# A two-block model with expert layers: scatter and gather moved inside an expert pair, and expert weights loaded in longer pieces

### What does this kernel compute?

```python
def hierarchical_moe(...):                      # first block
    for g in range(N_GROUPS):
        gu = jnp.einsum('td,edf->tef', t, w_gate_up[g])
        a, b = gu[..., :EXPERT_FF], gu[..., EXPERT_FF:]
        act = jax.nn.silu(a) * b * gate[:, g, :, None]
        y = y + jnp.einsum('tef,efd->td', act, w_down[g])

def expert_choice_ffn(xn, w_router, w_gate, w_up, w_down):   # second block, twice
    cap = EC_CAPACITY * S // N_EXPERTS
    aff = jax.nn.softmax(xn @ w_router, axis=-1)
    g, idx = lax.top_k(aff.swapaxes(1, 2), cap)
    xs = xn[bidx, idx]
    hid = jax.nn.silu(jnp.einsum('becd,edf->becf', xs, w_gate)) * jnp.einsum('becd,edf->becf', xs, w_up)
    y = jnp.einsum('becf,efd->becd', hid, w_down) * g[..., None]
    return jnp.zeros_like(xn).at[bidx, idx].add(y)
```

### Which lines change?

In the second block the scatter of a pair is taken out of the end of the pair. Its first half stands in the next pair after the gate and up products of the first expert, and its second half after that expert's turn; it goes through three banks (6, 7, 5). The gather for the next pair is cut in two, ahead of and behind the second expert's turn. VectorE's adds move accordingly. The last pair's scatter stands behind the loop.

All expert weights are loaded so that one partition takes consecutive rows of a matrix: 16 KB pieces for all but the first block's down (8 KB); before they were of 4 KB, and of 2 KB for the first block's gate and up. To match, the operands that meet them are read or written with a stride: the turned tokens and hidden rows, the normalised rows, the gains and the router's weights. The gains are loaded by more and smaller DMAs.

```diff
+        def by_rows(x):
+            return x.rearrange("p (h j q) -> p h q j", h=2, j=K // 2)
...
-        w_gu1 = a["w_gate_up"][0].rearrange("g e (k p) f -> p (g e) k f", p=P)
-        w_dn1 = a["w_down"][0].rearrange("g e (c p) d -> p (g e c) d", p=P)
+        w_gu1 = a["w_gate_up"][0].rearrange("g e (p k) f -> p (g e) k f", p=P)
+        w_dn1 = a["w_down"][0].rearrange("g e (p c) d -> p (g e) c d", p=P)
...
-        w_gate2, w_up2, w_down2 = (a[n].rearrange("l e (k p) f -> p (l e) k f", p=P)
+        w_gate2, w_up2, w_down2 = (a[n].rearrange("l e (h p j) f -> p (l e) h j f", h=2, p=P)
...
-                sp.dma_start(krows[s], w[:, i, part * (K // 2):(part + 1) * (K // 2), :]).then_inc(landed2[s], 16)
+                sp.dma_start(krows[s], w[:, i, part]).then_inc(landed2[s], 16)
...
-                pool.dma_start(all_cols[:, 33 * i:33 * i + 27], a["gains"][i]).then_inc(gains_in.sem, 16)
+                for c0, c1 in ((0, 2 * K), (3 * K, 27)):
+                    pool.dma_start(all_cols[:, 33 * i + c0:33 * i + c1], a["gains"][i][:, c0:c1])\
+                        .then_inc(gains_in.sem, 16)
+                for b, half in itertools.product(range(4), range(2)):
+                    c0 = 33 * i + 2 * K + 4 * half
+                    pool.dma_start(all_cols[32 * b:32 * b + 32, c0:c0 + 4],
+                                   a["gains"][i][:, 2 * K + 4 * half + b].rearrange("(q j) -> q j", j=K // 2),
+                                   allow_slow_non_contiguous=True).then_inc(gains_in.sem, 16)
...
-                    mm = pe.transpose(bank[2][:, c * P:(c + 1) * P], hid[:, c * P:(c + 1) * P], ident)
+                    mm = pe.transpose(bank[2][:, c * P:(c + 1) * P], hid[:, c::chunks], ident)
...
-            def scatter(X, it):
+            def scatter(X, it, gs=range(2 * T)):
...
-                for g in range(2 * T):
-                    if g >= 2:
-                        pe.wait_ge(X["added"].sem, X["added"].at(it * 8 + g - 1))
+                for g in gs:
+                    if g >= 3:
+                        pe.wait_ge(X["added"].sem, X["added"].at(it * 8 + g - 2))
...
-                    pe.matmul(bank[6 + g % 2][:, :], selgT[:, t * P:(t + 1) * P], ys[:, half * 512:(half + 1) * 512],
-                              start=True, stop=True).then_inc(X["scat"].sem, 1)
+                    pe.matmul(bank[SCATTER2[g % 3]][:, :], selgT[:, t * P:(t + 1) * P],
+                              ys[:, half * 512:(half + 1) * 512], start=True, stop=True).then_inc(X["scat"].sem, 1)
...
-                        mm = pe.transpose(bank[half][:, c * P:(c + 1) * P], xg[q][:, k * P:(k + 1) * P], ident)
+                        mm = pe.transpose(bank[half][:, c * P:(c + 1) * P], xg[q][:, k::K], ident)
...
                         for which in range(2):
+                            if which and not j and not first:
+                                pe.wait_ge(X["selgT_ok"].sem, X["selgT_ok"].at(it))
...
+                        if not j and not first:
+                            scatter(X, it - 1, range(T))
                         if j and not last:
-                            gather(X, it + 1)
+                            gather(X, it + 1, 0)
                         turn_hidden(X, it * 2 + j, 4)
                         if j:
                             turn_gates(X, it)
+                        if not j and not first:
+                            scatter(X, it - 1, range(T, 2 * T))
+                        if j and not last:
+                            gather(X, it + 1, 1)
                         pe.wait_ge(X["hT_ok"].sem, X["hT_ok"].at(it * 2 + (j + 1)))
+                        if j and not first:
+                            pe.wait_ge(X["added"].sem, X["added"].at(it * 8))
...
-                    scatter(X, it)
...
-                    pair2(pair, False)
-                pair2(NE2 // 2 - 1, True)
+                pair2(0, first=True)
+                with pe.Fori(1, NE2 // 2 - 1) as pair:
+                    pair2(pair)
+                pair2(NE2 // 2 - 1, last=True)
+                scatter(ex2, l * (NE2 // 2) + (NE2 // 2 - 1))
...
-                        v.tensor_scalar(xn[:, t, :], h[:, t, :], rstd[:, t:t + 1], None, ALU.mult)\
+                        v.tensor_scalar(by_rows(xn[:, t, :]), h[:, t, :], rstd[:, t:t + 1], None, ALU.mult)\
```

More of the change, by code:

```diff
@@ L1 @@
+import itertools
 from contextlib import ExitStack
@@ L457, in build @@
         PER_SLOT2 = 1 + NE2
+        SCATTER2 = (6, 7, 5)
         @block.sync
@@ L476, in load @@
                 else:
-                    sp.dma_start(ring[:, s * SLOT_COLS:(s + 1) * SLOT_COLS].rearrange("p (c d) -> p c d", d=D),
-                                 w_dn1[:, bass.ds((e4 * 4 + e) * 2, 4)]).then_inc(landed1[s], 16)
+                    sp.dma_start(ring[:, s * SLOT_COLS:(s + 1) * SLOT_COLS].rearrange("p (j c d) -> p j c d", j=2, d=D),
+                                 w_dn1[:, bass.ds(e4 * 4 + e, 2)]).then_inc(landed1[s], 16)
             sp.wait_ge(proj1.sem, len(PROJ1))
@@ L684, in _ @@
                 pool.nop(nofuse=True)
-                pool.dma_start(router2_w, a["w_router_2"][l].rearrange("(k p) e -> p k e", p=P))\
+                pool.dma_start(split(area(13264, K * NE2), h=2).rearrange("p h (j e) -> p h j e", j=K // 2),
+                               a["w_router_2"][l].rearrange("(h p j) e -> p h j e", h=2, p=P))\
                     .then_inc(rt2_in.sem, 16)
@@ L773, in wide, with gather @@
                 return mm
-            def gather(X, it):
+            def gather(X, it, part=None):
                 pe.wait_ge(X["sel"].sem, X["sel"].at(it + 1))
-                for c in range(K):
+                for c in range(K) if part is None else range(4 * part, 4 * part + 4):
                     mm = product(bank[c // 4][:, c % 4 * P:c % 4 * P + P],
                                  [(xn[:, t, c * P:(c + 1) * P], sel[:, t, :]) for t in range(T)])
-                mm.then_inc(X["gath"].sem, 1)
+                if part != 0:
+                    mm.then_inc(X["gath"].sem, 1)
             def turn_hidden(X, n, chunks):
@@ L928, in pair1 @@
                 for c in range(2):
-                    mm = pe.transpose(bank[3][:, c * P:(c + 1) * P], hid[:, c * P:(c + 1) * P], ident)
+                    mm = pe.transpose(bank[3][:, c * P:(c + 1) * P], hid[:, c:2 * P:2], ident)
                 mm.then_inc(X["hT"].sem, 1)
@@ L1054, in _, with pair2 @@
                 places(NE2, cum2_mm)
-                def pair2(pair, last):
+                def pair2(pair, first=False, last=False):
                     X = ex2
@@ L1080, in pair2 @@
                                 .then_inc(X["dn"].sem, 1)
-                    scatter(X, it)
                 gather(ex2, l * (NE2 // 2))
-                with pe.Fori(0, NE2 // 2 - 1) as pair:
-                    pair2(pair, False)
-                pair2(NE2 // 2 - 1, True)
+                pair2(0, first=True)
[3 more added lines that the diff above has]
+                scatter(ex2, l * (NE2 // 2) + (NE2 // 2 - 1))
         @block.scalar
@@ L1433, in first_pair, with add_rows, expert_pair @@
                 take_tokens(X, it, gain)
-            def expert_pair(X, it, e, gain, last):
+            def add_rows(X, it):
+                for g in range(2 * T):
+                    t, half = divmod(g, 2)
+                    v.wait_ge(X["scat"].sem, X["scat"].at(it * 8 + g + 1))
+                    hs = h[:, t, half * 512:(half + 1) * 512]
+                    v.tensor_tensor(hs, hs, bank[SCATTER2[g % 3]][:, :], ALU.add).then_inc(X["added"].sem, 1)
+            def expert_pair(X, it, e, gain, first=False, last=False):
                 v.wait_ge(X["sel"].sem, X["sel"].at(it + 1))
@@ L1441, in expert_pair @@
                     choose(X, it + 1, e + 2)
-                for n in (it * 2, it * 2 + 1):
+                for j in range(2):
+                    n = it * 2 + j
                     v.wait_ge(X["gu"].sem, (n + 1) * 4)
@@ L1445, in expert_pair @@
                     v.tensor_tensor(hid, silu, bank[3][:, :], ALU.mult).then_inc(X["hid"].sem, 1)
+                    if not j and not first:
+                        add_rows(X, it - 1)
                 if not last:
                     take_tokens(X, it + 1, gain)
[L1448 to L1452, removed]
             def expert_round(X, it0, pairs, gain):
                 first_pair(X, it0, gain)
-                with v.Fori(0, pairs - 1) as pair:
-                    expert_pair(X, it0 + pair, pair * 2, gain, False)
-                expert_pair(X, it0 + (pairs - 1), 2 * (pairs - 1), gain, True)
+                expert_pair(X, it0, 0, gain, first=True)
+                with v.Fori(1, pairs - 1) as pair:
+                    expert_pair(X, it0 + pair, pair * 2, gain)
+                expert_pair(X, it0 + (pairs - 1), 2 * (pairs - 1), gain, last=True)
+                add_rows(X, it0 + (pairs - 1))
             def list1(it, e2, q):
@@ L1719, in _ @@
```

(2 more changed lines are left out.)

### What did one profiled run look like?

How to read it: one execution, slowest core, us unless ns; L and a number is a source line. 1 busy time by engine, 2 the same in 40 slices (tenths; PEclk the granted TensorE clock), 3 DMA queues, 4 the chain that set the end, 5 groups by cost and what they waited for, 6 DMA issues and landing times.

```text
span 2417.2 us, 24657 instructions
## 1 busy us (share of the span) xinstructions
PE 2121.4 (88%) x9256; PEld 1024.4 (42%) x9256; DVE 627.0 (26%) x1280; ACT 425.9 (18%) x888; POOL 91.2 (4%) x121
## 2 busy tenths in 40 slices
PE   7997968777199998699999999899989699999996
PEld 3445433333144665353333333345764333344332
DVE  2215421110524453311111111143551311111112
ACT  0023011111121353100111111211551111111111
POOL 1000001110000000000000000000000000000000
PEclk9999979898699999899999999999999899999998
DMA  9022059999711100269999999512010499999995
GB/s 332 0 95 74 33 183 397 393 384 333 290 51 70 51 9 9 92 275 407 409 410 409 409 410 408 198 68 85 1 16 6 171 408 409 410 410 409 410 409 222
DMA packets 175374, 578.15 MB, mean 239 GB/s; under 512 B 7824, under 2 KB 11984, under 8 KB 174912
## 3 DMA queue, kind: packets, MB, share of 16 engines
q1 hardware_dynamic: 165040, 547.64, 58.1%
q0 software_dynamic: 9168, 25.30, 3.7%
q10 hardware_dynamic: 1088, 4.19, 0.4%
HBM read 572.91 MB, written 12.58 MB: 242 GB/s over the span
## 4 chain that ended last, share of the span: by engine, by line
PE 60%; issue 25%; DMA 8%; DVE 4%; ACT 2%; SPq 1%; DVEq 0%; ACTq 0%; POOLq 0%; POOL 0%
PE bank L699 29%; PE bank L770 14%; DMA ring<-in_w_gate_up 6%; PE bank L736 4%; PE bank L763 3%; PE bank L803 3%; PE bank L742 2%; PE bank L725 2%; PE bank L714 1%; DMA ring<-in_w_in 1%; PE bank L828 0%; SPq L477 0%; DVE h L1706 0%; ACT arena L1148 0%; ACT probs L1129 0%
## 5 line engine op out<-in xcount | busy, mean ns | idle before, releaser
L770 PE MATMUL bank<-ring,arena 128*64 128x512 f32 x3072 | 669.8, 594 | 18.1 <-ACT arena L1148 15.0
L770 PEld LDWEIGHTS bank<-ring,arena 128*64 128x64 f32 x3072 | 216.7, 137 | 447.6 <-issue 424.9
L763 PE MATMUL bank<-ring,arena 128*64 128x512 f32 x768 | 186.9, 640 | 55.3 <-DMA ring<-in_w_gate_up 43.8
L699 PE MATMUL bank<-xT_or_o,ring 128*128 128x512 f32 (+1 forms) x528 | 231.5, 593 | 0.0
L699 PE MATMUL bank<-arena 128*128 128x128 f32 (+4 forms) x1228 | 174.1, 300 | 5.4 <-DVE arena L1421 4.7
L699 PEld LDWEIGHTS bank<-arena 128*128 128x128 f32 (+1 forms) x1228 | 151.0, 198 | 46.6 <-issue 42.5
L1445 DVE TENSOR_TENSOR arena<-arena,bank 128x512 f32<-128x512 f32 x32 | 22.0, 688 | 547.9 <-PE bank L770 547.9
L699 PE MATMUL bank<-ring,arena 128*128 128x512 f32 x352 | 154.5, 601 | 3.5 <-issue 3.5
L699 PEld LDWEIGHTS bank<-xT_or_o,ring 128*128 128x128 f32 (+1 forms) x528 | 97.3, 185 | 130.1 <-issue 127.9
L699 PE MATMUL bank<-arena,probs 128*128 128x128 f32 x1040 | 145.8, 279 | 0.6 <-ACT probs L1141 0.6
L803 PE MATMUL bank<-arena 128*128 128x512 f32 x256 | 122.7, 617 | 22.2 <-ACT arena L1194 22.2
(11 more groups left out here) (269 smaller groups left out, 1429.9 us busy)
## 6 DMA issues: line engine op xcount, KB each, us to landing
ring<-in_w_down SPq DMA_DIRECT2D x80, 2048.0 KB, 15.1
ring<-in_w_gate SPq DMA_DIRECT2D x64, 2048.0 KB, 10.6
ring<-in_w_up SPq DMA_DIRECT2D x64, 2048.0 KB, 14.2
ring<-in_w_gate_up SPq DMA_DIRECT2D x32, 2048.0 KB, 21.3
ring<-in_w_in SPq DMA_DIRECT2D x8, 2048.0 KB, 19.8
ring<-in_w_out SPq DMA_DIRECT2D x6, 2048.0 KB, 20.0
arena<-rows_y ACTq DMA_DIRECT2D x4, 1024.0 KB, 13.4
tables<-in_second_const POOLq DMA_DIRECT2D x3, 1328.0 KB, 9.7
```

The lines of the kernel that those rows point to most:

```text
L699: mm = pe.matmul(o, lhs, rhs, start=(i == 0), stop=(i == len(pairs) - 1))
L763: mm = pe.matmul(o[C * n:C * n + C, :], lhs, rhs, start=(i == 0), stop=(i == len(pairs) - 1))
L770: mm = pe.matmul(o[C * half:C * half + C, :], lhs[k], krows[s0 + part][:, k - 4 * part, half * 512:(half + 1) * 512], start=(k == 0), stop ...
```

### How fast was the old version?

| what | value |
|---|---|
| time, median of 3 (lowest, highest) | 2416.69 us (2412.33, 2421.26) |
| profiled execution: its own time, span | 2418.93 us, 2417.2 us |
| mean granted TensorE clock | 0.956 |
| TensorE busy | 2121.4 us (88%) |
| VectorE, ScalarE busy | 627.0 us, 425.9 us |
| HBM read, mean over the span | 572.91 MB, 242 GB/s with what is written |
| second block, a down piece of 2048 KB, issue to landing | 15.1 us |
| first block, a gate and up piece of 2048 KB, issue to landing | 21.3 us |

### What happened to the run time?

Run time went down by 2.8%.

The changed kernel takes 2348.66 us (median of 4, 2342.22 to 2350.17); before it was 2416.78 us. The ratio is 0.9716, with a 95% interval of 0.9693 to 0.9739: 68.1 us less.

What follows compares the result with a forecast made beforehand. The prediction took TensorE and the weight loads as equal limits on the second block's experts, with the loads alone setting the pace afterwards. It summed 2417 - 44 (two layers) - 9 (first block) + 2 (costs) = 2366 us, range 2336 to 2398.

Steps and rivals of the forecast that it cites:

- two limits lay on top of each other: Second block's experts before: TensorE busy 57.89 of 61 us, and a pair's 25.2 MB at 410 GB/s take 61.4 us.
- TensorE's new order would take about 54 us a pair: Second block's pairs: scatter and wait lose about 5.4 us, gaps 2 us, so TensorE's period falls to about 54 us.
- a layer's end would follow its last weight by about 11 us: End of a second-block layer: products, copy and scatter follow the last weights' landing by about 11 us.
- 16 KB pieces would run at 421 GB/s: Second block's loads: 421 GB/s for 16 KB; a layer's 188.7 MB take 448 us in place of 461.
- a layer's last weights had lain ready for 9 us: End of a second-block layer: last weights landed at 1506.5 us; the end comes 9 us earlier at unchanged rate.
- the first block would gain 9 us: First block's experts, bound by the same loads, gain some 9 us.
- strides and small loads would cost 2 us: The small loads of gains and the strided turns cost perhaps 2 us.
- The other side: Expert loads at 398 GB/s, 3% slower; two layers lose 10 us, first block 5, about 2432 us; chance slower 0.05.

### Why was the prediction right, and where its steps missed?

**The main cause.** Before, a pair of the second block's experts was held by two equal limits: TensorE's order of work took 61.45 us, and 25.17 MB of weights at 410 GB/s took 61.4 us. The change lowered both: the moved scatter and gather brought TensorE's order to 57.3 us, and pieces of 16 KB in place of 4 KB brought the loads to 429 GB/s and 58.7 us. This took 49 us of a difference of 71 us between the profiled executions (68 us between the medians). In the first of the two layers, 20.4 us of 23.9 are the faster stream of weights and 3.5 us an end that follows the last weight sooner. Nearly all the rest lies in and beside the first block's expert loop, where the loads went from 388 to 422 GB/s and the loop from 224.6 to 208.8 us. Either part alone meets the other limit. With the longer pieces alone the pairs stayed 61.57 us apart, the loads dropped to 171 GB/s once a pair while they waited for slots, and the kernel took 2394.98 us (21 us less, all ahead of the second block's experts). With the new order alone the pairs stayed 61.4 us apart, TensorE waited up to 1.46 us at a time for weights, and the kernel took 2405.00 us (11 us less).

**That two limits lay on top of each other: right.** It was read from TensorE busy 57.89 of 61 us beside full DMA engines at 410 GB/s. What remained open in that trace, whether the 410 was a limit or only TensorE's pace, the two halves settled: both were limits.

**That TensorE's new order would take about 54 us a pair: mis-sized.** It takes 57.3 us. The scatter's 16 records were priced at the pace of the weight products, 3.6 us. They take 7.1 to 7.3 us, 0.44 us each, as they use all 128 columns of the array, while the weight products are of 64 columns and go in pairs (96 records in 20.82 us, 0.22 us each). So the scatter itself became only some 0.4 us shorter (7.67 to 7.30 us); most of the 4.2 us by which the order became shorter came from the waits, 1.39 us ahead of the scatter and those about the turns. The Trainium skill, TensorEngine Tiling (Array Packing), section Theoretical Speedup, gives up to 2x when the small dimension is at most 64; by that, the trace agrees, with 0.44 against 0.22 us. The miss cost little, as 57.3 us is still below the loads' 58.7, and the loads ran at 427 to 429 GB/s from the second pair on.

**That a layer's end would follow its last weight by about 11 us: right.** The weight landed at 1469.05 us and the last scatter ended at 1481.25, 12.2 us later.

**That 16 KB pieces would run at 421 GB/s: too low.** They ran at 429. The stream of a layer's weights took 445.4 us (1023.65 to 1469.05), where 448 were forecast; but it had taken 465.8 us before, and not the 461 from which the forecast started, so it gained 20.4 us where 13 were forecast. The estimate leaned on 369 GB/s for the first block's 2 KB pieces; that is the mean of a stretch with the block's end in it, and its steady part ran at 388.

**That a layer's last weights had lain ready for 9 us: about twice too much.** The prediction placed the last landing at 1506.5 us, which is the issue of the last pair of loads, 1491.5, plus a median of 15 us. The second load of that pair was issued only at 1494.94 and took 16.3 us, so it landed at 1511.2, and 3.5 us were left to gain. The new order alone shortened a layer by 4.2 and 4.6 us. This and the low rate partly cancel: 22 us a layer were forecast, 23.9 and 25.0 came.

**That the first block would gain 9 us: the term that was furthest off.** Its expert loop alone gave 15.8 us, with 6.0 us more in the stretches before and after it, parts of which also differ between executions (with the new order alone, which leaves the first block as it was, the stretch ahead of it was 4.4 us shorter). The loads went from 388 to 422 GB/s in the steady part; the loop's 88.1 MB at these rates are 227 and 209 us, by this estimate the size of the gain. Putting the 2 KB pieces of its gate and up weights back brought 386 GB/s and 2362.39 us, 13.7 us more. The forecast took one gain of about 3% for long pieces over both blocks, though the first block's went from 2 KB and the second's from 4 KB.

**That strides and small loads would cost 2 us: not seen.** Eight turns of the first block's rows took 1.11 us where they had taken 1.07, and the stretch before the first block's loads didn't grow.

**The other side,** that long pieces run slower, didn't come: the rate rose with every step from 2 to 16 KB. The time, 2348.7 us, lies in the range of 2336 to 2398, 17 us under the forecast of 2366. Between the profiled executions, which lie 3 us further apart than the medians, the layers gave 5 us more than forecast, the first block 13 us more, and the 2 us of costs did not show.

### What carries over to other kernels?

Where an engine shows almost no idle time and the DMA engines are full too, work out both periods for one unit of work: if they agree within a per cent, halves of a change will look poor when tried alone (here 21 and 11 us) and may be worth twice as much together (68 us). When weights stream at the limit, lay them out so that each partition takes the longest run of consecutive memory, and take up the permutation in the operands that meet them. A matrix product priced by another's records needs the same number of array columns.

### What did the runs show of the hardware?

**A piece costs a fixed time on its DMA engine.** A piece is the run of consecutive memory that goes to one partition. At a full queue, 4 KB pieces ran at 410 GB/s, 8 KB at 422 and 16 KB at 429. Per one of 16 engines these are 160, 311 and 611 ns a piece, on one line: about 10 ns fixed and 37.6 ns a KB (from 160 and 611 ns; 8 KB was run afterwards). For 2 KB the line gives 85 ns. The packets of the traces agree within 3%: their median times are 164, 314 and 613 ns for 4, 8 and 16 KB in the second block, and 85 ns for 2 KB in the first block of the kernel before. That block as a whole, with a third of its weights in 4 KB pieces and other traffic beside them, ran at 388 GB/s, and in the same stretch at 380 with the new order alone, which leaves it as it was. The Trainium skill, DMA: Bandwidth & Descriptors, section Where 436 GB/s comes from, has a ceiling of 435 GB/s for the DMA fabric, and the 429 here, the highest mean of a long stretch, agree with it. For loads from HBM it puts the limit lower, at about 358 GB/s for a core; this core, the only one that the program used, ran at 410 to 429 from HBM for 450 us at a time, and the measurement decides.

**Short pieces also hold up the issuing queue.** In the first block's loop SyncE took 11.68 us over two loads of gate and up, timeline of the kernel before:

```profile
481.53 11.68 SPq L475 DMA_DIRECT2D ring<-in_w_gate_up  x2
```

With 16 KB pieces, timeline of the kernel after:

```profile
467.82 0.86 SPq L481 DMA_DIRECT2D ring<-in_w_gate_up  x2
```

With gate and up alone back at 2 KB it was again 10.87 us. In the second block most pairs of loads took 3.8 us with 4 KB and with 16 KB pieces alike. What part of the first block's gain comes from earlier issue, and what part from the rate itself, wasn't told apart; as the DMA engines were full in both, and the rates alone give 227 and 209 us for the loop's loads, the rate is the likelier.
